# Rounding and splitting each weight unit three units ahead of TensorE instead of two

### Which function is being tuned?

```python
proj = h @ w_in[l]                      # 528 x 1024 by 1024 x 9248
(q, k, v, z, b_raw, a_raw, sc_b, sc_c, sc_x, gate_a, gate_b) = jnp.split(proj, SPLIT_POINTS, axis=-1)
...
def step(S, inp):                       # one chunk of the gated delta rule
    qk_c, qd_c, kd_c, u_c, w_c, gl_c = inp
    v_new = u_c - jnp.einsum("bhcd,bhde->bhce", w_c, S)
    o_c = (jnp.einsum("bhcd,bhde->bhce", qd_c, S)
           + jnp.einsum("bhij,bhje->bhie", qk_c, v_new))
    S = S * gl_c[..., None, None] + jnp.einsum("bhcd,bhce->bhde", kd_c, v_new)
    return S, o_c
```

### Which lines change?

Every call of `round_unit` and `split_unit` now handles the unit after the one it handled, and one more call of each at the start handles unit 0. The four buffers, the loads and PE's program stay as they are.

```diff
         def round_unit(e, u):
 
+            u += 1
             if u < NU:
                 e.wait_ge(s_raw[u % RAW], 16 * (u // RAW + 1))
                 if u >= RAW:
@@ act_program
+            round_unit(e, -1)
             round_unit(e, 0)
             round_unit(e, 1)
@@ pool_program
+            split_unit(e, -1)
             split_unit(e, 0)
             split_unit(e, 1)
```

### What does the profiler show before the change?

The page is one execution under the profiler, slowest core; times in us unless marked ns, Lnnn a source line. Parts: engine busy times, 40 slices in busy tenths (PEclk is TensorE's granted clock), DMA queues, the critical chain, the costliest instruction groups (busy, mean ns, idle before and its releaser), DMA issues.

```text
span 1929.5 us, 22582 instructions
## 1 busy us (share of the span) xinstructions
PE 1774.7 (92%) x9095; PEld 1481.8 (77%) x9095; DVE 823.4 (43%) x1292; ACT 646.5 (34%) x913; POOL 866.4 (45%) x480
## 2 busy tenths in 40 slices
PE   4998879999999999998999999989777989899987
PEld 4888768898898888876888878868565768677766
DVE  4467875644333301122000020159999660236732
ACT  4355213323232322223222232232122262256641
POOL 4146423232334644545555454444244384456652
PEclk9999968999999999998999999989898999899998
DMA  3734346554422233222223233312122212223222
GB/s 136 230 107 154 99 128 204 181 137 125 127 94 76 89 98 133 97 89 75 89 97 98 88 99 98 109 56 97 66 69 74 88 58 95 77 88 99 99 77 76
DMA packets 119807, 201.38 MB, mean 104 GB/s; under 512 B 32112, under 2 KB 71176, under 8 KB 119704
## 3 DMA queue, kind: packets, MB, share of 16 engines
q1 hardware_dynamic: 118360, 197.47, 31.8%
q10 hardware_dynamic: 1344, 2.48, 0.4%
HBM read 170.46 MB, written 29.46 MB: 104 GB/s over the span
## 4 chain that ended last, share of the span: by engine, by line
PE 68%; DVE 19%; DMA 4%; SPq 3%; POOL 2%; issue 2%; ACT 2%; DVEq 0%; ACTq 0%
PE ps L391 55%; DVE ps L1176 6%; PE ps L1640 4%; DVE cacc L1985 2%; DMA d_p<-dec 1%; DMA w_raw<-in_w 1%; PE ps L835 1%; DVE inv L580 1%; DVE tmp L2178 1%; PE ps L881 1%; PE ps L845 1%; PE ps L888 1%; PE ps L843 1%; DVE prd L577 1%; PE ps L892 1%
## 5 line engine op out<-in xcount | busy, mean ns | idle before, releaser
L379 POOL TENSOR_TENSOR w_lo<-w_raw,w_hi 128x1024 fp32r<-128x1024 f32 x264 | 633.4, 2409 | 587.2 <-ACT w_hi L373 586.5
L391 PE MATMUL ps<-hp_hi,w_hi 128*128 128x512 f32 (+2 forms) x1760 | 592.0, 366 | 49.4 <-DVE u_in L2162 13.6
L391 PE MATMUL ps<-hp_lo,w_hi 128*128 128x512 f32 (+2 forms) x1760 | 581.8, 361 | 0.0
L391 PE MATMUL ps<-hp_hi,w_lo 128*128 128x512 f32 (+2 forms) x1760 | 581.1, 360 | 0.0
L391 PEld LDWEIGHTS ps<-hp_hi,w_hi 128*128 128x128 f32 x1760 | 318.7, 194 | 117.7 <-issue 26.7
L391 PEld LDWEIGHTS ps<-hp_lo,w_hi 128*128 128x128 f32 x1760 | 318.4, 194 | 51.3 <-issue 2.2
L391 PEld LDWEIGHTS ps<-hp_hi,w_lo 128*128 128x128 f32 x1760 | 317.1, 193 | 49.7
L373 ACT ACTIVATE w_hi<-w_raw 128x1024 fp32r<-128x1024 f32 x264 | 277.4, 1053 | 202.1 <-DMA w_raw<-in_w 177.7
L1176 DVE SCALAR_TENSOR_TENSOR ps<-u_in,par,ps 128x511 f32<-128x511 f32 (+14 forms) x240 | 177.4, 739 | 8.0
L2108 DVE TENSOR_TENSOR tmp<-tmp,ps 128x512 f32<-128x512 f32 x22 | 15.1, 687 | 229.0 <-PE ps L391 229.0
L1985 DVE SCALAR_TENSOR_TENSOR cacc<-ps,par,cacc 128x528 f32<-128x528 f32 x96 | 73.6, 767 | 60.4 <-ACT cacc L1680 57.7
(11 more groups left out here) (353 smaller groups left out, 2402.2 us busy)
## 6 DMA issues: line engine op xcount, KB each, us to landing
w_raw<-in_w SPq DMA_DIRECT2D x264, 512.0 KB, 3.5
d_x<-zero SPq DMA_DIRECT2D x1, 4128.0 KB, 15.5
d_y<-zero SPq DMA_DIRECT2D x1, 4128.0 KB, 28.5
d_at<-at SPq DMA_DIRECT2D x16, 256.0 KB, 3.2
d_kc<-kc SPq DMA_DIRECT2D x16, 256.0 KB, 3.3
d_qd<-eg SPq DMA_DIRECT2D x16, 256.0 KB, 3.2
d_p<-dec SPq DMA_DIRECT2D x16, 256.0 KB, 3.2
AT<-d_at SPq DMA_DIRECT2D x16, 256.0 KB, 5.7
```

What stands on the lines that cost most here:

```text
L379: e.tensor_tensor(w_lo[:, u % RAW, :], w_raw[:, u % RAW, :], w_hi[:, u % RAW, :].bitcast(F32), ALU.subtract).then_inc(s_lo, 1)
L391: mm = e.matmul(ov, w, r[:, k, t0:t1], start=(first and n == 0 and p3 == 0), stop=(last and n == len(tiles) - 1 and p3 == 2))
```

### How fast was the old version?

| | before |
|---|---|
| median time | 1930.75 us |
| profiled execution, its own time | 1931.66 us |
| its span | 1929.5 us |
| PE busy | 1774.7 us (92%) |
| POOL busy | 866.4 us (45%) |
| DVE busy | 823.4 us (43%) |
| ACT busy | 646.5 us (34%) |
| ACT rounding `w_hi` (L373) | 264 times, mean 1053 ns |
| POOL splitting `w_lo` (L379) | 264 times, mean 2409 ns |
| load of a unit, issue to landing | 3.5 us, median |

### What was expected?

The prediction took PE, busy 92% of the span, to bound the kernel. Later TR copies summed to 67.8 us in eight slots, less 7.2 us to spare: about 60 us more, so 1990 us, range 1971 to 2006 us.

### Faster or slower?

Slower: a run takes 5.2% more time than it did.

The changed kernel took 2031.57 us (median of 4 runs, 2029.43 to 2034.98) against 1930.47 us of the kernel before timed beside it: a ratio of 1.0524, with 95% between 1.0499 and 1.0549, so 101 us slower. The profiled execution has a span of 2027.8 us, 98.3 us more than before.

The account below looks back on a forecast made before the run.

Parts of the forecast that it names:

- The stall of PE for the TR copy: Recurrence, eight slots: TR copy moves later by 67.8 us in sum, less 7.2 us to spare, so PE waits about 60 us.
- 15.8 us had been expected: Slot 5, where the d_x and d_y write precedes the loads: TR copy 16.7 us later, about 0.9 us to spare.
- the 5.6 us expected: Slots 3, 4 and 6: TR copy 6.5 us later in each, with about 0.9 us to spare.
- four times 7.0 us: Slots 7, 9, 11 and 13: TR copy 7.9 us later in each, with about 0.9 us to spare.
- about 60 us that PE, in order, has nothing else to do in: Recurrence: 67.8 us of later TR copies less 7.2 us to spare, as PE idle time.
- some of the 60 us might be absorbed: Recurrence: waits the slots already have may take up part of the about 60 us; no size given.
- A longer lead therefore has almost nothing to remove in the dense stages: Dense stages: little to gain, since PE waits for split weights only 4.0 us in all.
- ACT's next step waits for PE there anyway: Dense stages: rounds may start only with PE one unit further and the load landed, but ACT's next step waits regardless.
- the prediction had allowed for a little there: Kernel start: the third unit rounded there may add a little ahead of the first product; no size given.
- The range: Whole kernel: 1971 to 2006 us around a predicted 1990 us, with chance 0.93 for slower by over 0.3%.

### Why was the prediction right in its direction and too small?

The main cause of the 101 us is the order of SP's queue in the recurrence: in the eight slots with two weight units, ACT's second round of weights waits for a load that SP issues behind the reads of the chunk data for a later slot, which themselves wait for the slot's last products; and the copy of `TR`, which PE's first products of the next slot read, stands behind that round in ACT's program. With those loads issued ahead of the reads, and the longer lead kept everywhere, the kernel took 1949.39 us instead of 2031.57 us: 82 of the 101 us.

- **The stall of PE for the TR copy: right.** The prediction read it from when the same data had been rounded one slot later in the kernel before, and summed 60.6 us over eight slots; PE's wait measured 58.3 us. That the late copy stood in PE's way in full held as well, with the write of `d_x` and `d_y` making one stall 15.1 us long, where 15.8 us had been expected. The closeness of the sum is in part luck: the other three stalls in slots with `z` units were longer than the 5.6 us expected (6.4 to 7.1 us), and the four in slots with `sc` units shorter in sum than four times 7.0 us (5.9, 5.3, 5.1 and 6.8 us), and these errors nearly cancel.
- **The step that failed: "about 60 us that PE, in order, has nothing else to do in" was taken as the whole price of the stalls.** It has no term for what PE does after them, and the eight idle stretches also cost clock. After each, the granted clock was at half (1.2 instead of 2.4 GHz) for the next products: those of 128x512 started 0.42 to 0.43 us apart instead of 0.23 to 0.24 us, and the products after the stalls took 22.0 us longer in all. With extra products put into the stalls, so that PE waited 10.9 us for the copy instead of 58.3 us, the granted clock was 1.00 in the first two slots behind them, and the kernel took 2014.45 us instead of 2031.57 us, though the copy of `TR` came as late. The prediction even allowed that some of the 60 us might be absorbed; hardly any was, and the correction went the other way. The Trainium skill, "TensorE: Matmul & The Clock Gate", section "HAM oscillation — how this bites in real kernels", prices such a loss as the time spent at the lower clock times one half. By a mean granted clock of 0.89 over the 342 us of the slots (75 us at half) that would be an estimate of 38 us; the traces show 22.0 us, since the half-clock stretches of the profile lie partly over idle time (from 370.6 to 377.3 us, in the first stall, PE ran nothing and the granted clock was already 0.74), so the measurement decides.
- **"A longer lead therefore has almost nothing to remove in the dense stages": right on the gain, wrong in putting the cost there at nothing.** PE's 4.0 us of waits for `w_lo` did go. But with the lead of three kept only outside the recurrence the kernel took 1946.6 us, 14.8 us over the kernel before. The prediction had reasoned that ACT's next step waits for PE there anyway. In that run's trace the first product starts 2.0 us later, because ACT rounds a third unit ahead of the norm's root (the prediction had allowed for a little there); the first stage adds 5.0 us, the recurrence 1.6 us and the rest 5.0 us. In the first stage the changed kernel's PE waits 7.6 us for a Silu that ACT runs behind a round which itself waited 13.2 us for its load; in the kernel before ACT waited for the same load too, for 8.4 us, but behind that Silu, and PE did not wait. The two writes of zeros to `d_x` and `d_y`, 4128 KB each and 15.4 and 28.5 us to landing, share the queue with it. That this is what the 5.0 us are was read from the trace and not tried by itself.
- **The range.** By PE's products in the two traces, 59.6 us of stall, 22.0 us of clock and 16.7 us outside the slots make up the 98.3 us by which the span grew; the range reached only 75 us over the kernel before, which the stalls and the clock pass without the rest.

### What carries over to other kernels?

A prefetch distance belongs to a whole chain of queues: before an engine handles an item earlier, look where the item's load stands in the issuing queue and what that queue waits for, and what the engine keeps behind the new wait. In the run with the longer lead outside the recurrence only, ACT waited 653 us for loads and the kernel was 15 us slower; the eight waits for a load that held PE up as well cost 82 us, with what followed them. When a change makes PE idle, add the clock to the idle time: here 58.3 us of idleness brought another 22.0 us.

### What was unexpected of the hardware?

- In the recurrence from slot 3 on the granted clock was 1.00 throughout before, and fell to a mean of 0.77 to 0.94 per slot in slots 3 to 6 once PE sat idle there (58.3 us in eight stalls of the recurrence, the longest 15.1 us). Products of 128x512 then started 0.42 to 0.43 us apart instead of 0.23 to 0.24 us, until the clock rose again a few us into the work.
- Adding work made the changed kernel faster: 206 products put where PE waited for the copy of `TR`, about 0.23 us each and 47 us of PE time, took 17 us off (2014.45 instead of 2031.57 us).
- A load of 512 KB, 3.4 us to landing in the median of the changed kernel, was waited for 6.1 us after its issue in slot 3, where three reads of 256 KB went out just ahead of it, and another load and two more such reads just behind it.
